# RWKV chunk inverses with one job of 16 products a step in place of two of 8

## What was changed

The two head groups of a level become one: `w` and `p` are one job of 16 products each (8 heads, 2 directions), with a PSUM bank of 512 columns for `w` and one for `p`; `e` is one copy of 512 columns, `A` one sum and one transpose of 512. The start `st`, its transpose `T`, `x` and `Ax` keep their groups. `CHUNK_ORDER` is a new list.

```diff
--- before.py
+++ after.py
@@ -1254,10 +1254,9 @@
 
 
 CHUNK_ORDER = """
-Ax1-1 A41-1 A10+0 sa-1 xv+0 lo1+1 st0+1 w20+0 Esa-1 y1-1 A11+0 w21+0 e20+0 e21+0 lm0+1 p20+0 Exv+0 y2-1 p21+0 T0+1 A20+0 st1+1
-A21+0 Ey-1 S-1 w00+1 U-1 e00+1 w30+0 bk+0 w31+0 tv+1 lm4+0 e30+0 p30+0 T1+1 e31+0 A30+0 p31+0 w01+1 p00+1 A31+0 Etv+1 w40+0
-e01+1 p01+1 e40+0 lm1+1 r0+2 A00+1 A01+1 Er0+2 w41+0 Ebk+0 lm2+1 p40+0 r1+2 w10+1 A40+0 Er1+2 e41+0 w11+1 x0+0 e10+1 x1+0
-e11+1 p41+0 lm3+1 p10+1 p11+1 lo0+2 Ax0+0
+Ebk-1 w4-1 e4-1 Er0+1 r1+1 w1+0 x0-1 e1+0 x1-1 Er1+1 p4-1 Ax0-1 p1+0 Ax1-1 A4-1 sa-1 lo0+1 A1+0 lo1+1 xv+0 w2+0 lm3+0 st0+1 st1+1
+y1-1 Esa-1 e2+0 p2+0 T0+1 y2-1 S-1 T1+1 lm0+1 A2+0 w0+1 w3+0 Ey-1 e0+1 lm4+0 U-1 tv+1 lm2+1 lm1+1 e3+0 Etv+1 p3+0 Exv+0 p0+1 bk+0
+r0+2 A3+0 A0+1
 """.split()
 
 
@@ -1386,21 +1385,23 @@
                             for d in range(2):
                                 last = nc.tensor.transpose(K.ps[:, bank_of["bk"][d], HD * h:HD * h + HD], both(d, h, i), K.ident[half[d], half[d]])
                     elif name[0] == "w":
-                        m, g = int(name[1]), int(name[2])
+                        m = int(name[1])
                         after(f"lm{m}", i)
                         if m:
-                            after(f"A{m - 1}{g}", i)
+                            after(f"A{m - 1}", i)
                         else:
-                            after(f"T{g}", i)
-                            after(f"A{LEVELS - 1}{g}", i - 2)
+                            after("T0", i)
+                            after("T1", i)
                         joined = lm[:, lm_slot[f"lm{m}", i]]
-                        for h in group(g):
-                            last = straight(2 * par + g, square(joined), lambda d, h: turned[half[d], par, h, :], h, HD * (h % 4))
+                        for h in range(H):
+                            last = straight(2 * par, square(joined), lambda d, h: turned[half[d], par, h, :], h, HD * h)
                     elif name[0] == "p":
-                        m, g = int(name[1]), int(name[2])
-                        after(f"e{m}{g}", i)
-                        for h in group(g):
-                            last = straight(2 * par + g, square(w_sb[par]), lambda d, h: inv[half[d], par, h, :], h, 256 + HD * (h % 4))
+                        m = int(name[1])
+                        after(f"e{m}", i)
+                        if m == 0:
+                            after(f"A{LEVELS - 1}", i - 2)
+                        for h in range(H):
+                            last = straight(2 * par + 1, square(w_sb[par]), lambda d, h: inv[half[d], par, h, :], h, HD * h)
                     elif name[0] == "x":
                         g = int(name[1])
                         after("U", i - 1)
@@ -1413,7 +1414,7 @@
                     elif name == "sa":
                         for g in range(2):
                             after(f"Ax{g}", i)
-                            after(f"A{LEVELS - 1}{g}", i)
+                        after(f"A{LEVELS - 1}", i)
                         after("Er1", i + 2)
                         after("Ebk", i)
                         for h in range(H):
@@ -1452,9 +1453,8 @@
                 for name, i in steps["act"]:
                     par, third = i % 2, i % 3
                     if name[0] == "e":
-                        m, g = int(name[1]), int(name[2])
-                        after(f"w{m}{g}", i)
-                        last = nc.scalar.activation(w_sb[par][:, 256 * g:256 * g + 256], K.ps[:, 2 * par + g, 0:256], ACT.Copy)
+                        after(f"w{name[1]}", i)
+                        last = nc.scalar.activation(w_sb[par], K.ps[:, 2 * par, :], ACT.Copy)
                     elif name[:2] == "lo":
                         g = int(name[2])
                         after(f"E{halves[g if lat else 0]}", i)
@@ -1507,8 +1507,7 @@
                         after("lo1", i)
                         if (name, i) in lm_before:
                             level, j = lm_before[name, i]
-                            for g in range(2):
-                                after(f"w{level[2]}{g}", j)
+                            after(f"w{level[2]}", j)
                         last = nc.gpsimd.tensor_tensor(heads(lm[:, lm_slot[name, i]]), heads(low[:, par]), mask(int(name[2]), H), ALU.mult)
                     last.then_inc(done["pool"], 1)
 
@@ -1531,7 +1530,7 @@
                     elif name[0] == "T":
                         g = int(name[1])
                         after(f"st{g}", i)
-                        after(f"w{LEVELS - 1}{g}", i - 2)
+                        after(f"w{LEVELS - 1}", i - 2)
                         last = nc.vector.transpose(flat(turned[:, par, 4 * g:4 * g + 4, :]), flat(inv[:, par, 4 * g:4 * g + 4, :]))
                     elif name[:2] == "Ax":
                         g = int(name[2])
@@ -1541,13 +1540,13 @@
                         after("sa", i - 1)
                         last = nc.vector.tensor_tensor(x[:, cols], xv[:, cols], K.ps[:, bank_of[f"x{g}"][0], 0:256], ALU.add)
                     elif name[0] == "A":
-                        m, g = int(name[1]), int(name[2])
-                        after(f"p{m}{g}", i)
-                        grown = flat(inv[:, par, 4 * g:4 * g + 4, :])
-                        last = nc.vector.tensor_tensor(grown, grown, K.ps[:, 2 * par + g, 256:512], ALU.add)
+                        m = int(name[1])
+                        after(f"p{m}", i)
+                        grown = flat(inv[:, par])
+                        last = nc.vector.tensor_tensor(grown, grown, K.ps[:, 2 * par + 1, :], ALU.add)
                         if m < LEVELS - 1:
                             link(last)
-                            last = nc.vector.transpose(flat(turned[:, par, 4 * g:4 * g + 4, :]), grown)
+                            last = nc.vector.transpose(flat(turned[:, par]), grown)
                     else:
                         after("S", i)
                         st = K.stateT
```

## What the kernel has to compute

```python
def rwkv7_scan(r, w, k, v, a, b, s0):
    def step(S, inp):
        r_t, w_t, k_t, v_t, a_t, b_t = inp
        sa = jnp.einsum('bhvk,bhk->bhv', S, a_t)
        S = S * w_t[:, :, None, :] + sa[..., None] * b_t[:, :, None, :] + v_t[..., None] * k_t[:, :, None, :]
        return S, jnp.einsum('bhvk,bhk->bhv', S, r_t)
    ...
    S_fin, ys = lax.scan(step, s0, xs)
    return jnp.moveaxis(ys, 0, 1), S_fin
...
    yc_f, sc_f = rwkv7_scan(rc, wc_f, kc, vc, ac, bc, s0)
    yc_b, sc_b = rwkv7_scan(*[flip(t) for t in (rc, wc_b, kc, vc, ac, bc)], s0)
    y_f, _ = rwkv7_scan(r, w_f, k, v, a, b, sc_f)
    y_b, _ = rwkv7_scan(*[flip(t) for t in (r, w_b, k, v, a, b)], sc_b)
```

## Baseline

| | |
|---|---|
| median of 3 runs | 1859.47 us (1857.03 to 1860.66) |
| the profiled execution: its time, its span | 1864.56 us, 1862.5 us |
| PE, DVE, ACT, POOL busy, share of the span | 87%, 39%, 20%, 4% |
| mean granted TensorE clock, share of full speed | 0.938 |
| context chunk stage, first to last product at L1341 | 302.5 to 373.7 us |
| latent chunk stage, the same | 428.1 to 505.6 us |

### One profiled run, no edit

One profiled execution on the slowest core, in us unless ns is written; L12 is line 12 of the kernel. 1 busy time (PEld: TensorE's weight loads), 2 busy tenths in 40 slices (PEclk: granted clock), 3 DMA queues, 4 the chain that ended last, 5 costly groups with the idle time before them and its releaser, 6 DMA issues.

```text
span 1862.5 us, 28888 instructions
## 1 busy us (share of the span) xinstructions
PE 1612.7 (87%) x12658; PEld 1068.7 (57%) x12658; DVE 726.5 (39%) x1322; ACT 374.4 (20%) x876; POOL 76.3 (4%) x94
## 2 busy tenths in 40 slices
PE   6999998988998766565656799999999999999998
PEld 3666557958845322222212376769984577679963
DVE  1005465675564000000000235556664254646664
ACT  2110133444422100001000224320010124310000
POOL 0000003304220000000000000000000000000000
PEclk9999999988998887878878899999999999999999
DMA  9532121040066999999999852124464532225450
GB/s 369 210 131 91 48 70 47 4 181 3 3 251 258 390 428 428 427 428 428 428 429 428 361 183 92 67 116 157 160 226 179 195 111 77 85 96 221 181 192 23
DMA packets 35583, 381.90 MB, mean 205 GB/s; under 512 B 6977, under 2 KB 10433, under 8 KB 12673
## 3 DMA queue, kind: packets, MB, share of 16 engines
q1 hardware_dynamic: 35458, 380.04, 50.8%
HBM read 378.98 MB, written 1.05 MB: 204 GB/s over the span
## 4 chain that ended last, share of the span: by engine, by line
PE 49%; DMA 13%; DVE 3%; ACT 2%; SPq 1%; issue 1%; DVEq 0%; PEldq 0%
PE psum L2906 15%; DMA weight_ring<-in_w_moe 8%; PE psum L1961 8%; PE psum L2968 7%; PE psum L2287 5%; DMA arena<-in_w_moe 4%; PE psum L1934 3%; PE psum L2290 3%; PE psum L2440 2%; PE psum L2428 1%; PE psum L152 1%; PE psum L2407 1%; SPq L2244 1%; PE psum L2316 0%; DMA arena<-in_mlstm_norm 0%
## 5 line engine op out<-in xcount | busy, mean ns | idle before, releaser
L1961 PE MATMUL psum<-weight_ring,arena 128*32 128x512 f32 x624 | 142.0, 718 | 104.3 <-DMA arena<-in_w_moe 52.9
L2906 PE MATMUL psum<-arena 128*128 128x128 f32 x1408 | 165.2, 275 | 1.7 <-DVE arena L3104 1.7
L2906 PEld LDWEIGHTS psum<-arena 128*128 128x128 f32 x1408 | 161.0, 192 | 2.0 <-issue 2.0
L2107 DVE COPY arena<-psum 128x512 f32<-128x512 f32 x16 | 11.1, 692 | 357.9 <-PE psum L1961 357.9
L1961 PEld LDWEIGHTS psum<-weight_ring,arena 128*32 128x32 f32 x624 | 36.6, 129 | 175.5 <-issue 175.5
L2906 PE MATMUL psum<-arena,weight_ring 128*128 128x128 f32 x1056 | 129.6, 280 | 6.3 <-DVE arena L3142 4.2
L2906 PEld LDWEIGHTS psum<-arena,weight_ring 128*128 128x128 f32 x1056 | 125.0, 196 | 8.7 <-issue 5.8
L1961 PE MATMUL psum<-arena 128*32 128x512 f32 x400 | 89.5, 716 | 46.3 <-DMA weight_ring<-in_w_moe 46.3
L2287 PE MATMUL psum<-arena,weight_ring 128*128 128x256 f32 x512 | 120.4, 386 | 2.9 <-ACT arena L2502 2.9
L1341 PE MATMUL psum<-arena 64*64 64x64 f32 x3328 | 109.2, 223 | 10.9 <-POOL arena L1512 8.2
L1341 PEld LDWEIGHTS psum<-arena 64*64 64x64 f32 x3328 | 101.8, 137 | 17.2 <-POOL arena L1512 8.6
(11 more groups left out here) (499 smaller groups left out, 2285.6 us busy)
## 6 DMA issues: line engine op xcount, KB each, us to landing
weight_ring<-in_w_moe SPq DMA_DIRECT2D x55, 2048.0 KB, 22.3
arena<-in_w_moe SPq DMA_DIRECT2D x41, 2048.0 KB, 25.3
weight_ring<-in_w_in SPq DMA_DIRECT2D x23, 2048.0 KB, 8.6
weight_ring<-in_w_mod SPq DMA_DIRECT2D x12, 2048.0 KB, 8.3
weight_ring<-in_w_gate SPq DMA_DIRECT2D x12, 2048.0 KB, 8.4
weight_ring<-in_w_up SPq DMA_DIRECT2D x12, 2048.0 KB, 7.9
weight_ring<-in_w_down SPq DMA_DIRECT2D x12, 2048.0 KB, 7.9
weight_ring<-in_w_out SPq DMA_DIRECT2D x6, 2048.0 KB, 7.8
```

Of the source, the lines that this page charges most:

```text
L1961: last = nc.tensor.matmul(K.ps[strip(j), 4, :], xsT[:, e // 4 % 2, k, strip(e % 4)], ws[j][:, k, :], start=(k == 0), stop=(k == KT - 1), s ...
L2906: last = nc.tensor.matmul(K.ps[:, bank, P * n:P * n + P], lhs, rhs, start=(n == 0 and k == 0 and name in ("m1", "m5", "m6")), stop=(k == 3 ...
```

## Expected

The prediction took TensorE to set the pace in the chunk stages. Its losses, 1.6 + 2.6 + 2.4 + 3.5 = 10.1 us, less about 3 for fewer matmul kind changes, gave 7 us more: 1866 us, between 1857 and 1874.

## On the chip

New time over old: 1.0057, so slower.

The kernel takes 1869.94 us with the change (median of 5 runs, 1865.18 to 1874.17), against 1857.03 us before in the same series (5 runs). The ratio is 1.0057, with an interval of 1.0041 to 1.0073: 10.6 us slower, between 7.6 and 13.6 (the two medians are 12.9 us apart). The profiled execution of after took 1868.78 us, its span is 1866.7 us.

A forecast was written before the change was run, and what follows sets the result against it.

The forecast's parts named there:

- TensorE sets the pace in the middle frames: Middle of the latent stage: TensorE busy 10.00 of 10 us, so relieving VectorE (85%) and ScalarE (52%) mostly gains nothing.
- The gaps of one level: Chain through one level: second product follows after a copy, about 0.8 us; next level after sum and transpose, about 1.7.
- The middle frames: Steady frames: other chunks' jobs fill the gaps, except between w2 and p2 in context, some 0.4 us in each of four chunks.
- The start of each stage: First w0 of each stage waits for both POOL start pairs, two operations of 636 ns later: 1.3 us a stage.
- the first frame: First frame of each stage, without an older chunk to fill it: loses about 1.2 us net a stage.
- The last frame: Last frame of each stage: w3, p3 and w4 stand nearly alone, costing about 2.3 us in context, 1.2 in latent.
- The credit of 3 us for fewer changes between kinds of matmul: TensorE in the chunk stages: about 3 us taken off the summed losses for fewer changes between kinds of matmul.
- The strongest way to the other side: Ten fewer semaphore hand-overs a chunk each save TensorE 0.1 us, end gaps stay covered: about 1852 us; faster by over 0.2%: 0.18.

## Afterwards

### Why the prediction was right, and where its terms were off

The kernel became slower by 10.6 us (7.6 to 13.6), and the main cause is the merging at the two ends of each chunk stage. With one job of 16 products, the second product of a level waits for a copy of 512 columns and the next level for a sum and transpose of 512 columns, with no other half to compute meanwhile. With the halves put back in the first and last chunk of each stage alone, the loss fell to 4.3 us; with them put back in the two middle chunks alone it stayed at 10.8; with them back everywhere, in the new order, 1.3 us were left. In the profiles, the waits of TensorE for these copies, sums and transposes grew from 1.5 to 8.2 us in the context stage and from 1.0 to 5.5 in the latent one.

TensorE sets the pace in the middle frames, so a lighter VectorE and ScalarE earn nothing: right. They lost 8.6 and 5.6 us of work and the time rose. The Trainium skill says in "Perfetto Trace Analysis", section "Optimizing Scalar/DVE Operations", that grouping into larger operations can improve throughput if the engine is saturated. This case agrees with the condition: neither engine was saturated (VectorE was busy 39% of the span and 8.53 of 10 us in the middle of the latent stage, ScalarE 20% and 5.21 us), and grouping didn't pay.

The gaps of one level: a copy with hand-overs was put at about 0.8 us and the sum with transpose at about 1.7 us. In the trace of after, `p3` of the last context chunk starts 368.26 - 366.43 = 1.83 us after `w3`, a job of about 1.08, which leaves 0.75; `w4` starts 371.04 - 369.34 = 1.70 us after `p3` has given way to the next job. Right in both sizes.

The middle frames: one open gap of 0.4 us more in each of four context chunks, between `w2` and `p2`, 1.6 us in all. In the two middle chunks `p2` waits 0.70 us for the copy where it waited 0.18, 0.5 more each, so the size holds.

The start of each stage: 1.3 us for the first product, which was said to wait for both starts on POOL. Measured from the first score product to it, context 6.73 us before (295.73 to 302.46) and 8.04 after (290.50 to 298.54), latent 7.21 and 8.52: 1.31 us twice. What it waits for in the trace is the mask product `lm0`, which POOL takes up behind both starts in the new order. With the halves back everywhere in this order it came just as late, at 8.03 us, so the order alone is enough for this term. With merged jobs in the old order it came at 8.61 us, after the transpose of the second start, as the prediction had it.

The term that was sized worst is the first frame: 1.2 us net a stage. TensorE stands there four times after the change, 0.60 to 0.78 us each, 2.8 us in either stage, and not at all before. One of the four in the context stage is the gap of `w2` and `p2`, which the prediction counted apart. With it the forecast for both first frames is 2.8 us, and the waits are 5.5. The new order puts no other job into these gaps; what the prediction took off to come to 1.2 us net, it doesn't say.

The last frame was put at 2.3 us in the context stage and 1.2 in the latent one. There the waits of the last chunk grew from 1.20 to 3.96 us and from 1.0 to 2.7, so by 2.8 us, 0.5 of it again at `p2`, and by 1.7: right in context, a little low in latent.

The credit of 3 us for fewer changes between kinds of matmul stood on no row, and no run shows it. The waits grew by 13.8 us (2.6 at the starts, 11.2 for copies, sums and transposes) and the stages by 13.2, so about 0.6 us are left for all that became shorter. The latent middle frame, which is busy throughout, shrank by 0.36 us, the context one not at all. That any of this comes from the changes of kind wasn't tested apart.

The sum over both stages is then 13.2 us in the profiled executions, where the prediction had 7. Of the 6 us between them the first frames make 2.7, the credit 2.4, the last frames and middle gaps the rest, all with the same sign. The measured time, 1869.94 us, lies within the stated range of 1857 to 1874: the direction and the main cause were found, and that two terms off by 5 us together still fitted is owed to the width of the range.

The strongest way to the other side, which had fewer hand-overs save TensorE 0.1 us each in eight chunks, didn't show: the middle frames changed by less than half a microsecond in either direction.

### What to carry to other kernels

Merging two half jobs into one saves fixed costs on the engines beside the bottleneck and takes away the overlap between the halves; the bottleneck pays wherever no other work lies between a job and its successor. In a software pipeline count those places frame by frame: a full middle can hide the longer chain (here 0.45 us more in one stage's middle frame, 0.36 less in the other's), while the fill and the drain pay it at each level. With four chunks a stage, two are ends, and keeping the fine grain there cost 4.3 us instead of 10.6. None of the variants was faster than the kernel before, since the engines that the merging relieves weren't the ones that set the pace.

### What the runs showed of the hardware

The fixed part of a short instruction can be estimated from the two sizes: going from 256 to 512 columns adds 213 ns to ScalarE's copy from PSUM (384 to 597), 281 to VectorE's sum with a PSUM operand (401 to 682) and 266 to its transpose (445 to 711), so that, if the time grows evenly with the columns, some 170, 120 and 180 ns don't depend on the size. The transpose had been guessed at 850 ns; it took 711.

A low clock can pass for a wait in frame lengths. With the merged jobs in the old order, a job of score products took 3.68 us at a granted clock of 0.50 (1.2 GHz) against 2.00 in the kernel before at 1.00 (2.4 GHz), and the first frames grew by some 6 and 2 us (an estimate from such durations) that no wait explains. The clock of a stretch has to be read before its length is laid to waits.

A TensorE that shows 10.00 of 10 us busy did 304 records in one such window before and 272 in another after; the two windows hold different jobs. The Trainium skill warns in "Perfetto Trace Analysis", section "Identifying the Most-Contended Engine", that matmul busy time is no good measure of the distance to the limit, because matmuls are pipelined. This case agrees in a small way: the latent frame from chunk 2 to 3 is busy throughout before and after (19.61 of 19.61 us, 19.25 of 19.25) and became 0.36 us shorter with the same jobs. The lengths of frames, from one job's start to the same job's start a chunk later, told what changed.
